# Dense expert products: eight more first-layer blocks in the head, gate broadcast after the last gate products

### What is the reference?

```python
def chunk(args):
    xc, ic, gc = args
    act = jax.nn.gelu(jnp.einsum('cd,ced->ce', xc, u_tab[ic]), approximate=False) * gc
    return jnp.einsum('ce,ced->cd', act, v_tab[ic])
...
h = rmsnorm(x, p['norm_ffn'][l]) * (1 + scale2) + shift2
x = x + gate2 * peer(h, p, l)
```

### What was edited?

In the head a first-layer block follows every fourth gate group: blocks 2 to 9. Ten blocks are then ahead of their use, a lead that falls back to two between steps 7 and 87. The products that don't fit the four buffers go to the room of `g2bc`, eight buffers (`product_slots` deals them out). The broadcast into `g2bc` comes in two halves behind steps 97 and 99, through the banks of the gate products, and `fin_sum` waits for it. The loads follow the new order.

```diff
--- before.py
+++ after.py
@@ -101,11 +101,37 @@
     return min(NPART * GROUPS, GROUPS + GROUPS * (i // QI) + min(GROUPS, (i % QI + 1) * 8 // 7))
 
 
+HEAD = 10
+
+
+def lead(s):
+    return HEAD - max(0, min(HEAD - 2, (s - 7) * (HEAD - 2) // 80))
+
+
+def hidden_by(s):
+    return min(ETILES, s + lead(s) + 1)
+
+
+def product_slots():
+
+    last, out = {}, []
+    for s in range(ETILES):
+        while len(out) < hidden_by(s):
+            k = min(k for k in range(SBUFS + 8) if last.get(k, -2) <= s - 2)
+            out.append((k, last.get(k)))
+            last[k] = len(out) - 1
+    return out
+
+
+PROD = product_slots()
+FAR_LAST = max(i for i in range(ETILES) if PROD[i][0] >= SBUFS)
+
 FIRST_STEPS = {2: (24, 32)}
 FIRST_CALLS = EXPH + 8
 ROUTE_STEPS = {1: (0, 6), 2: (40, 54)}
 ROUTE_AT = 2 * EXPH + 10
 FIN_AT = {104: 0, 108: 1}
+SPREAD_AT = {97: 0, 99: 1}
 
 OUT_ORDER = [(t, j) for j in range(2) for t in range(1, NT)]
 UNIT_ROWS = {l: 2 if l in (0, 1, 4, 7, 10) else 1 for l in range(16)}
@@ -316,7 +342,9 @@
         hbias_0 = at(kk_row.offset, DR)[0:1, :]
 
         hr = Region(ident.offset + P + NT * D, ident.offset + P + NT * D + KD * T)
-        sgel = hr(SBUFS, ND)
+        sgel_own = hr(SBUFS, ND)
+        sgel_far = at(g2bc.offset, 2 * D // ND, ND)
+        sgel = [(sgel_own[:, k, :] if k < SBUFS else sgel_far[:, k - SBUFS, :]) for k, _ in PROD]
         half = lambda v, *dims: v.bitcast(mybir.dt.bfloat16).rearrange("p (a b c) -> p a b c", a=dims[0], b=dims[1], c=dims[2])
         one_j = half(hr(2 * P * GRP // 2), 2, P, GRP)
         one_i = [half(hr(3 * QI * GRP // 2), 3, QI, GRP) for _ in range(2)]
@@ -514,14 +542,17 @@
             sp.wait_ge(S("c_sum"), 1)
             for i in range(VB):
                 load_v(i)
+            nh = 0
             for i in range(ETILES):
-                if i + UB < ETILES:
-                    sp.wait_ge(S("s_mm"), i + 1)
-                    load_u(i + UB)
-                if i >= 2 and i - 2 + VB < ETILES:
-                    sp.wait_ge(S("v_mm"), i - 1)
-                    load_v(i - 2 + VB)
-                if i == 100:
+                while nh < hidden_by(i):
+                    if nh + UB < ETILES:
+                        sp.wait_ge(S("s_mm"), nh + 1)
+                        load_u(nh + UB)
+                    nh += 1
+                if i + VB < ETILES:
+                    sp.wait_ge(S("v_mm"), i + 1)
+                    load_v(i + VB)
+                if i == 98:
                     sp.wait_ge(S("x_out"), 16)
                     sp.wait_ge(S("xc_out"), 16)
                     sp.wait_ge(S("a_ok"), (NPART - 1) * QI)
@@ -1067,10 +1098,6 @@
                     for k in range(4 * g, 4 * g + 4):
                         m = pe.transpose(ps[:, 4 + i % 2, P * (k % 4):P * (k % 4) + P], hTl[:, k, P * (t - 1):P * t], ident)
                     m.then_inc(S("h2_mm"), 1)
-            for c in range(2):
-                m = spread(40, c, 2 * c)
-            m.then_inc(S("gate_mm"), 1)
-
             def hidden(i):
 
                 pe.wait_ge(u_here[i % UB], 16 * (i // UB + 1))
@@ -1084,11 +1111,9 @@
 
                 pe.wait_ge(v_here[i % VB], 16 * (i // VB + 1))
                 pe.wait_ge(S("a_ok"), i + 1)
-                if i == 0:
-                    pe.wait_ge(S("gate_ok"), 3)
                 for r in range(2):
                     for c in range(2):
-                        m = pe.matmul(ps[:, 2 * r + c, :], sgel[:, i % SBUFS, P * r:P * r + P], vs[i % VB][:, 512 * c:512 * c + 512],
+                        m = pe.matmul(ps[:, 2 * r + c, :], sgel[i][:, P * r:P * r + P], vs[i % VB][:, 512 * c:512 * c + 512],
                                       start=(i == 0), stop=(i == ETILES - 1))
                 m.then_inc(S("v_mm"), 1)
 
@@ -1116,15 +1141,22 @@
             pe.wait_ge(S("slT_ok"), 2)
             for g in range(GROUPS):
                 gate_group(g)
-            ng = GROUPS
-            for i in range(2, ETILES):
-                hidden(i)
-                back(i - 2)
-                while ng < groups_by(i - 2):
+                if g % 4 == 3:
+                    hidden(2 + g // 4)
+            ng, nh = GROUPS, HEAD
+            for i in range(ETILES):
+                while nh < hidden_by(i):
+                    hidden(nh)
+                    nh += 1
+                back(i)
+                while ng < groups_by(i):
                     gate_group(ng)
                     ng += 1
-            back(ETILES - 2)
-            back(ETILES - 1)
+                if i in SPREAD_AT:
+                    c = SPREAD_AT[i]
+                    pe.wait_ge(S("g_ev"), NPART * GROUPS)
+                    pe.wait_ge(S("gate_ok"), 2 + c)
+                    spread(40, c, 6).then_inc(S("gate_mm"), 1)
 
 
         @block.scalar
@@ -1396,16 +1428,14 @@
             for i in range(2 * (GT - 1)):
                 act.wait_ge(S("h2_mm"), 1 + i + 1)
                 own.do(A(h2[:, 1 + i // 2, 512 * (i % 2):512 * (i % 2) + 512], ps[:, 4 + i % 2, :], ACT.Copy), S("h2_ok"))
-            act.wait_ge(S("gate_mm"), 3)
-            own.do(A(g2bc[:, :, :].rearrange("p c n -> p (c n)"), ps[:, 0:4, :].rearrange("p a b -> p (a b)"), ACT.Copy), S("gate_ok"))
             route_exp(3)
 
             def gelu_out(i):
 
                 act.wait_ge(S("s_mm"), i + 1)
-                if i >= SBUFS:
-                    act.wait_ge(S("v_mm"), i - SBUFS + 1)
-                A(sgel[:, i % SBUFS, :], ps[:, 4 + i % 2, 0:ND], ACT.Gelu).then_inc(S("gel_ok"), 1)
+                if PROD[i][1] is not None:
+                    act.wait_ge(S("v_mm"), PROD[i][1] + 1)
+                A(sgel[i], ps[:, 4 + i % 2, 0:ND], ACT.Gelu).then_inc(S("gel_ok"), 1)
 
             def gates_out(g):
 
@@ -1434,14 +1464,21 @@
                 A(gates[:, d, :], ps[:, 6 + d, 2 * P:3 * P], ACT.Copy).then_inc(S("slT_ok"), 1)
             for g in range(GROUPS):
                 gates_out(g)
-            ng, ne, nr = 2, GROUPS, 4
+                if g % 4 == 3:
+                    gelu_out(2 + g // 4)
+            ng, ne, nr = HEAD, GROUPS, 4
             for i in range(ETILES):
-                while ng < min(i + 3, ETILES):
+                while ng < hidden_by(i):
                     gelu_out(ng)
-                    while ne < groups_by(ng - 2):
-                        gates_out(ne)
-                        ne += 1
                     ng += 1
+                while ne < groups_by(i):
+                    gates_out(ne)
+                    ne += 1
+                if i - 2 in SPREAD_AT:
+                    c = SPREAD_AT[i - 2]
+                    act.wait_ge(S("gate_mm"), 3 + c)
+                    act.wait_ge(S("v_mm"), FAR_LAST + 1)
+                    own.do(A(g2bc[:, c, :], ps[:, 6:8, :].rearrange("p a b -> p (a b)"), ACT.Copy), S("gate_ok"))
                 for t in range(1, GT):
                     if i == ROUTE_STEPS[t][1]:
                         route_exp(nr)
@@ -2116,7 +2153,7 @@
 
                 dve.wait_ge(S("gel_ok"), i + 1)
                 dve.wait_ge(S("g_ev"), GROUPS * (i // QI + 1))
-                V.tensor_tensor(sgel[:, i % SBUFS, :], sgel[:, i % SBUFS, :], gmat[:, i % (2 * QI), :], ALU.mult).then_inc(S("a_ok"), 1)
+                V.tensor_tensor(sgel[i], sgel[i], gmat[:, i % (2 * QI), :], ALU.mult).then_inc(S("a_ok"), 1)
 
             def fin_sum(t):
 
@@ -2129,6 +2166,7 @@
                     of = ps[:, 2 * (t - GT):2 * (t - GT) + 2, :].rearrange("p a b -> p (a b)")
                 else:
                     of = h2[:, t, :]
+                dve.wait_ge(S("gate_ok"), 3 + min(t, 1))
                 rown.do(V.tensor_tensor(yo[t], of, g2bc[:, min(t, 1), :], ALU.mult))
                 rown.settle()
                 V.tensor_tensor(xr[:, t, :], xr[:, t, :], yo[t], ALU.add).then_inc(S("x2_ok"), 1)
@@ -2165,7 +2203,6 @@
                 route_sub(ts, tsum, "top_sub")
                 gate_tile(t, t - 1)
             dve.wait_ge(S("h2_ok"), 2 * (GT - 1))
-            dve.wait_ge(S("gate_ok"), 3)
             dve.wait_ge(S("ld_io128"), 16)
             dve.wait_ge(S("hTd_ok"), 1)
             rown.do(V.tensor_copy(iota8[:, 0, :, :], iota128.unsqueeze(2).to_broadcast([P, P, GRP])))
```

### Where does the old version spend its time?

One profiled execution on the slowest core, in us unless ns is written; L12 is line 12 of the kernel. 1 busy time (PEld: TensorE's weight loads), 2 busy tenths in 40 slices (PEclk: granted clock), 3 DMA queues, 4 the chain that ended last, 5 costly groups with the idle time before them and its releaser, 6 DMA issues.

```text
span 2589.3 us, 43618 instructions
## 1 busy us (share of the span) xinstructions
PE 2349.7 (91%) x18034; PEld 1654.9 (64%) x18034; DVE 1770.1 (68%) x3464; ACT 497.8 (19%) x1002; POOL 960.1 (37%) x774
## 2 busy tenths in 40 slices
PE   5998987878899998997899799999999999999997
PEld 2554544867788884443488677776776767775664
DVE  0111154235688887675799887789899888875767
ACT  2111123324345341101122211000001000000101
POOL 0000000000155661443530005667665667764652
PEclk8998997988999998998999679999999999999998
DMA  9224032040176763777793028999999999999997
GB/s 312 98 99 162 1 114 73 3 162 2 59 234 217 248 215 123 304 244 275 292 333 139 18 66 322 374 388 385 408 407 356 409 409 409 398 401 412 409 409 306
DMA packets 199455, 647.01 MB, mean 250 GB/s; under 512 B 25222, under 2 KB 27142, under 8 KB 198298
## 3 DMA queue, kind: packets, MB, share of 16 engines
q0 software_dynamic: 110592, 402.70, 41.4%
q1 hardware_dynamic: 88666, 241.52, 25.1%
HBM read 635.50 MB, written 8.65 MB: 249 GB/s over the span
## 4 chain that ended last, share of the span: by engine, by line
PE 63%; DVE 13%; DMA 12%; issue 5%; ACT 3%; POOL 3%; SPq 0%; DVEq 0%; POOLq 0%; ACTq 0%
PE ps L1080 9%; PE ps L1091 9%; DMA arena<-in_peer_v,arena 8%; PE ps L601 7%; PE ps L1102 5%; PE ps L1056 4%; PE ps L852 3%; POOL arena L2257 2%; PE ps L1006 2%; PE ps L996 2%; PE ps L963 2%; PE ps L1021 2%; DMA arena<-in_peer_u,arena 2%; PE ps L603 2%; DVE arena L2080 2%
## 5 line engine op out<-in xcount | busy, mean ns | idle before, releaser
L1091 PE MATMUL ps<-arena 128*128 128x512 f32 x1024 | 466.3, 599 | 20.1 <-DVE arena L2119 20.1
L1080 PE MATMUL ps<-arena 128*128 128x256 f32 x2048 | 478.5, 388 | 0.0
L2257 POOL DMA_INDIRECT arena<-in_peer_u,arena x256 | 340.8, 1331 | 342.5 <-DVE arena L1873 186.7
L1080 PEld LDWEIGHTS ps<-arena 128*128 128x128 f32 x2048 | 391.7, 195 | 68.3 <-issue 19.7
L2257 POOL DMA_INDIRECT arena<-in_peer_v,arena x256 | 299.1, 1168 | 202.5 <-DVE arena L2080 141.3
L2080 DVE SCALAR_TENSOR_TENSOR arena<-arena 128x1024 f32<-128x1024 f32 x252 | 315.3, 1283 | 81.2 <-DMA arena<-in_peer_v,arena 80.7
L2245 POOL DMA_INDIRECT arena<-in_peer_u,arena x128 | 175.1, 1368 | 500.8 <-DVE arena L1873 318.3
L1091 PEld LDWEIGHTS ps<-arena 128*128 128x128 f32 x1024 | 194.9, 192 | 219.3 <-issue 212.5
L2075 DVE SCALAR_TENSOR_TENSOR arena<-arena 128x1024 bf16<-128x1024 f32 x256 | 303.4, 1222 | 39.0 <-DMA arena<-in_peer_u,arena 38.2
L1102 PEld LDWEIGHTS ps<-arena 128*128 128x128 bf16 x3072 | 206.3, 156 | 69.3 <-issue 46.6
L1102 PE MATMUL ps<-arena 128*128 128x32 bf16 x3072 | 209.2, 243 | 23.0 <-DVE arena L2112 22.2
(11 more groups left out here) (361 smaller groups left out, 3332.5 us busy)
## 6 DMA issues: line engine op xcount, KB each, us to landing
arena<-in_uT SPq DMA_DIRECT2D x128, 512.0 KB, 6.8
arena<-in_peer_v SPq DMA_DIRECT2D x128, 512.0 KB, 6.8
arena<-in_w_ada SPq DMA_DIRECT2D x12, 2048.0 KB, 14.3
arena<-in_peer_wq SPq DMA_DIRECT2D x12, 2048.0 KB, 10.3
arena<-in_w_in SPq DMA_DIRECT2D x6, 2048.0 KB, 8.1
arena<-in_w_out SPq DMA_DIRECT2D x4, 2048.0 KB, 9.0
arena<-in_peer_u,arena POOLq DMA_INDIRECT x384, 10.0
arena<-in_peer_v,arena POOLq DMA_INDIRECT x384, 10.4
```

The lines of the kernel that those rows point to most:

```text
L1080: m = pe.matmul(ps[:, 4 + i % 2, 0:ND], us[i % UB][:, k, :], hTd[:, k, :], start=(k == 0), stop=(k == KD - 1))
L1091: m = pe.matmul(ps[:, 2 * r + c, :], sgel[:, i % SBUFS, P * r:P * r + P], vs[i % VB][:, 512 * c:512 * c + 512], start=(i == 0), stop=(i == ...
L2257: pool.indirect_dma_start(gring[:, n % RING, :], None, a[("peer_u", "peer_v")[e]][0], bass.IndirectOffsetOnAxis(ap=ids[:, t, m:m + 1], axi ...
```

### How fast was the old version?

| | |
|---|---|
| median of three runs | 2588.68 us |
| profiled execution, its own time | 2591.14 us |
| its span | 2589.3 us |
| TensorE busy | 2349.7 us (91%) |
| VectorE busy | 1770.1 us (68%) |
| ScalarE busy | 497.8 us (19%) |
| `hidden` matmuls (line 1080) | 478.5 us |
| `back` matmuls (line 1091) | 466.3 us |
| gate products (line 1102) | 209.2 us |

### What was expected?

It took VectorE to bound the head, TensorE and transfers the steps, and transfers the last 240 us. Head growth of about 4 us, paid by the broadcast's 3.57 us, and the steps' return sum to about 15 us gained: 2574 us (2560 to 2587).

### Faster or slower?

The edit cost 0.58% of the run time.

The kernel with the change takes 2605.89 us, median of ten runs (2598.55 to 2611.47), against 2589.67 us for the kernel before (ten runs, 2584.07 to 2595.95). The ratio is 1.0058, 95% interval 1.0045 to 1.0072: slower by 15 us by the ratio and by 16 us by the medians, where 2574 us was forecast. The profiled execution has a span of 2604.8 us against 2589.3 us.

The account below looks back on a forecast made before the run.

Parts of the forecast that it names:

- the price of a block there: Head: each of eight added first-layer blocks costs TensorE 3.51 us as in the steps, 28 us in all.
- the 4 us of the prediction: Head: 28 us of blocks don't quite fit 23 us of idle time, so it grows by about 4 us.
- the idle time: Head: TensorE idles 23.0 us in the 33 gate groups, nearly all behind VectorE's one-hots.
- its way to no gain: Head: lowered clock, blocks 5 us and more, growth over 15 us eats the steps' return: 2588 us; within 0.3% had chance 0.20.
- the steps' return: Steps 7 to 87: eight blocks leave, 28 us of TensorE work; less than that comes back, about 15 us in sum.
- The 0.73 that the prediction read: Head, 1400 to 1500 us: the granted clock in the profile row, with almost no transfers.
- only in two spots: Around 1700 and 1950 us: VectorE's routing sets the pace and gives nothing.
- The part about transfers: Steps: transfers at 409 GB/s, share 1.03, also limit; eight loads going ahead are 10 us. Last 240 us transfer-bound, unchanged.
- The broadcast did no harm, as predicted: Tail: the broadcast, 3.57 us on the chain, moves where transfers are waited for and pays for the head's growth.

### Why was the prediction wrong?

The prediction put eight first-layer blocks into TensorE's idle time in the head, the stretch in which the first gates are made ahead of all steps. It let the head grow by 4 us, the broadcast of the second gates, moved to the end, pay for that, and the steps return 15 us. The measured change is 2605.9 us against 2589.7 us (ratio 1.0058, interval 1.0045 to 1.0072).

- **The main cause is the head, and the step that failed is the price of a block there.** Eight blocks were put in at 3.51 us, the price in the steps, 28 us against 23 us of idle time. Seven of them cost 4.92 to 6.18 us each. The nine first-layer blocks between the first gate group and the first second-layer block add up to 48.3 us on the chain, where before it was one of 4.99 us. That is 43.3 us more, and TensorE's idle time in front of the gate products, which could take it, gave only 23.0 - 3.8 = 19.2 us. The head grew from 86.7 to 109.5 us. With seven eighths of each added block left out, and all else of the change in place, the head took 87.5 us and the kernel 2580.5 us instead of 2605.9. At 3.51 us nine blocks would be 31.6 us; the other 16.7 us are the lower clock. Without them the head would have grown by some 6 us (an estimate, 22.8 - 16.7), near the 4 us of the prediction: the idle time was read rightly, the price was not.
- **The clock could be read before, and the prediction even priced it, as its way to no gain.** That rival had blocks of 5 us and more and a head longer by over 15 us, which is what happened; its 2588 us was still too low because it kept the steps' return. The 0.73 that the prediction read is a mean over 100 us that hold both levels. Before the change the granted clock is 0.50 to 0.53 from 1445 to 1515 us, and the one block at the end of the head took 4.99 us instead of 3.51. A head that is to hold more work has to be priced at the clock that this head has. With the same blocks cut into quarters behind every gate group, the clock stayed at 0.50 from 1450 to 1530 us, a block cost 7.44 us, the head 121.4 us and the kernel 2617.5 us.
- **The steps' return was mis-sized: some 3 to 7 us, not 15.** In the trace of the whole change steps 8 to 88 are 3.1 us shorter than before (692.5 to 689.4 us). With the head's blocks cut to one eighth the kernel is 6.7 us below the one with the broadcast moved alone, with 28 us of TensorE work gone from the steps. The prediction held TensorE and the transfers for the limit and let VectorE set the pace only in two spots. In truth steps 8 to 56 take 419.4 us before and 421.7 us after, and 419.1 us after with half the bytes in every gather. VectorE's busy time in them is 380.5 and 380.4 us, and TensorE's wait for the gated products grew from 5.1 to 17.5 us between steps 28 and 56. What became shorter ahead of step 28 (8.4 us) was waited for behind it. That VectorE's work between two products, row sums with sorting and routing in some steps, is the limit there rests on these waits; no run with less of this work was tried.
- **The part about transfers was right where it applied.** Steps 56 to 88, at a DMA share of 1.02, became 5.4 us shorter, though 14.0 us of TensorE work left them; four loads of 512 KB left with it, 5.1 us at 409 GB/s by the prediction's own way of counting (an estimate). With 2 KB instead of 4 in every gathered row they became 13.8 us shorter, and the whole change lost 3.4 us instead of 16.
- **The broadcast did no harm, as predicted.** Moved alone it gave 2587.2 us, ratio 0.9989 (0.9973 to 1.0004). Its matmuls cost the last steps, which wait for transfers, nothing that can be measured; that moving it pays 3.6 us is within the noise.

### What carries over to other kernels?

Price work that is moved into idle time at the clock of the place it goes to, not of the place it leaves: read the granted clock there in stretches of a few microseconds, and the duration of the same instruction if it stands there already. Then ask of every stretch that loses work what else ends its waits; TensorE at 100 in 100 didn't mean that shorter matmuls shorten the steps, since VectorE's order of work in one part and the transfers in another had nearly the same pace. A lead in one engine's work that is paid back on a fixed schedule returns only what the steps on that schedule can use.

### What did the runs show of the hardware that was not expected?

TensorE's clock stayed at the lower of its two levels (1.2 of 2.4 GHz, shown as 0.50) while the engine was busy 50.00 of 50.00 us (1450 to 1500 us, with the blocks in quarters), with 24 gate products of 32 columns and four first-layer passes in turn. The Trainium skill, on the page "TensorE: Matmul & The Clock Gate", section "HAM oscillation — how this bites in real kernels", gives the absence of long idle gaps on TensorE as the rule. This run does not agree: by the profile, in which the ends of matmuls are modelled, there was no gap, and the clock was down.

The two kinds of product feel the clock very differently. Twenty-four gate products take 1.45 to 1.50 us at 0.50 and 1.44 to 1.57 us at 1.00 in the steps, while a first-layer pass takes 1.86 / 4 = 0.465 us at 0.50 and 3.51 / 16 = 0.219 us at 1.00. So by these numbers the gate products in the head of the kernel before lost hardly anything at the lower clock, and no duration there gave a warning but the one block of 4.99 us.
